# Rebuilding the rotary stage of a hybrid encoder layer: columns by halves, folded norm weights, squares on ScalarE, the key norm as the exponential's scale

### What does this kernel compute?

```python
  h = rms_norm(x, mix_norm); u = h @ w_in       # columns: fourier 512 | q 8x64 | k 2x64 | v 2x64

def gqa_attention(q, k, v, q_norm, k_norm):     # S = 2048 positions, heads of 64
    q = rms_norm(q.reshape(b, s, 8, 64), q_norm)      # norm of every head by itself
    k = rms_norm(k.reshape(b, s, 2, 64), k_norm)
    q = apply_axial_rope(q, tables); k = apply_axial_rope(k, tables)
    scores = q . k / sqrt(64)                         # 4 query heads share a key head
    p = softmax(scores); return p @ v

def rotate(x, cos, sin):                         # done on columns 0:32 (row) and 32:64 (column) of a head
    x1, x2 = x[..., :16], x[..., 16:]
    return concat([x1 * c - x2 * s, x1 * s + x2 * c])
```

### What was edited?

The rotary stage does the same arithmetic in another layout and on other engines:

- The columns of w_in for q and k are reordered on the host, so that all first halves of the rotated pairs come ahead of all second halves (`_rotary_order`: half, head, axis, 16). The sine product then reads the two halves in reverse order. qT and kT2 get each head back as half, axis, 16, the same for q and k.
- The norm weights are multiplied into the tables by POOL once for each sequence (four products of 1024 columns; `gain_mul` goes). Tables, operand buffers and product buffers move in the arena; the tables now lie where the Fourier matrices were, and SP loads them once the last even transform is done (s_dE) instead of after line 584's products.
- The squares go from DVE to ACT (`square_heads`); DVE keeps the two reductions (8 heads, 2 heads).
- The inverse roots go from ACT (Ln, Exp) to POOL: two small scalar instructions and two powers of -0.5, of 8 and 2 columns (`head_root`). For k the 1/8 of the softmax is taken in: 1/sqrt(sum + 64 eps) is (1/8)/sqrt(sum/64 + eps).
- The key norm is not multiplied into k. It is kept in rk (one column for each key tile and key head), and is the exponential's scale, a per-partition operand in the place of the constant 0.125. So the sum for k goes straight to krot, twice.
- The copy of qT goes from DVE to ACT. The operand buffers and bank pairs are three instead of two, the banks for transposes two instead of four, and PE runs two projections ahead.
- w_out's second half is loaded by POOL after the last tile, since a product buffer lies in its place.

```diff
-                sp.wait_ge(s_wf, (s + 1) * 32)
-                sp.dma_start(out=cos_t, in_=cos_d.rearrange("p (t f) -> p t f", t=NT)).then_inc(s_rope, 16)
-                sp.dma_start(out=sin_t, in_=sin_d.rearrange("p (t f) -> p t f", t=NT)).then_inc(s_rope, 16)
+                sp.wait_ge(s_dE, (s + 1) * 8)
+                sp.dma_start(out=cos_k, in_=cos_d.rearrange("p (t f) -> p t f", t=NT)).then_inc(s_rope, 16)
+                sp.dma_start(out=sin_k, in_=sin_d.rearrange("p (t f) -> p t f", t=NT)).then_inc(s_rope, 16)
...
-                pool.dma_start(out=wout_a, in_=wout_d[512:1024, :].rearrange("(c p) f -> p c f", p=128)).then_inc(s_wouta, 16)
-                def gain_mul(T):
...
+                for j, (dst, raw) in enumerate(((cos_q, cos_k), (sin_q, sin_k), (cos_k, cos_k), (sin_k, sin_k))):
+                    if j >= 2:
+                        pool.wait_ge(s_tab, s * 4 + j - 1)
+                    pool.tensor_tensor(out=dst, in0=raw, in1=gqk[:, (0, 2, 1, 3)[j], :].unsqueeze(1).broadcast_to([128, NT, 64]),
+                                       op=ALU.mult).then_inc(s_tab, 1)
...
                 def sin_mul(T):
                     n = s * NT + T
-                    pool.wait_ge(s_qg, n + 1)
-                    pool.wait_ge(s_rope, (s + 1) * 32)
+                    pool.wait_ge(s_kvev, n + 1)
                     if T >= 2:
-                        pool.wait_ge(s_qadd, n - 1)
-                    for f in range(2):
...
+                        pool.wait_ge(s_qadd, 3 * (n - 1))
+                    for c0, heads, tab in ((0, 8, sin_q), (512, 2, sin_k)):
+                        w = heads * 64
+                        qsrc = qkb[T % 3][:, c0:c0 + w].rearrange("p (f h d) -> p f h d", f=2, h=heads)[:, ::-1, :, :]
+                        sinb = tab[:, T, :].rearrange("p (f d) -> p f d", f=2).unsqueeze(2).broadcast_to([128, 2, heads, 32])
+                        tdst = t2b[T % 2][:, c0:c0 + w].rearrange("p (f h d) -> p f h d", f=2, h=heads)
                         pool.tensor_tensor(out=tdst, in0=qsrc, in1=sinb, op=ALU.mult).then_inc(s_qs, 1)
...
+                def head_root(T):
+                    n = s * NT + T
+                    pool.wait_ge(s_qss, n + 1)
+                    pool.tensor_scalar(out=qv[T % 2][:, 0:8], in0=qss[T % 2][:, 0:8], scalar1=1.0 / 64, scalar2=EPS,
+                                       op0=ALU.mult, op1=ALU.add)
+                    pool.tensor_scalar(out=qv[T % 2][:, 8:10], in0=qss[T % 2][:, 8:10], scalar1=64.0 * EPS, scalar2=1.0,
+                                       op0=ALU.add, op1=ALU.mult).then_inc(s_qv, 1)
+                    pool.wait_ge(s_qv, n + 1)
+                    if T >= 2:
+                        pool.wait_ge(s_rot, n - 1)
+                    pool.tensor_tensor(out=qr[T % 2][:], in0=qv[T % 2][:, 0:8], in1=nhalf[:, 0:8], op=ALU.pow)
...
+                    pool.tensor_tensor(out=rk[:, T, :], in0=qv[T % 2][:, 8:10], in1=nhalf[:, 0:2], op=ALU.pow).then_inc(s_qr, 1)
+
                 for T in range(NT):
-                    if T + 1 < NT:
-                        gain_mul(T + 1)
                     sin_mul(T)
+                    head_root(T)
...
+                pool.dma_start(out=wout_a, in_=wout_d[512:1024, :].rearrange("(c p) f -> p c f", p=128)).then_inc(s_wouta, 16)
...
                 project(0)
+                project(1)
                 for T in range(NT):
-                    if T + 1 < NT:
-                        project(T + 1)
+                    if T + 2 < NT:
+                        project(T + 2)
                     turn(T)
...
+                def square_heads(T):
+                    n = s * NT + T
+                    act.wait_ge(s_kvev, n + 1)
                     if T >= 2:
                         act.wait_ge(s_rot, n - 1)
+                    act.activation(out=t1b[T % 2], in_=qkb[T % 3], func=AF.Square).then_inc(s_qsq, 1)
...
-                first(0)
+                copy(0)
+                square_heads(0)
+                copy(1)
                 for T in range(NT):
                     if T + 1 < NT:
-                        first(T + 1)
-                    second(T)
+                        square_heads(T + 1)
+                    if T + 2 < NT:
+                        copy(T + 2)
+                    evac(T)
...
-                    act.activation(out=PT[i % 3][:], in_=pp[i % 2][:, :], func=AF.Exp, scale=0.125).then_inc(s_pt, 1)
+                    act.activation(out=PT[i % 3][:], in_=pp[i % 2][:, :], func=AF.Exp, scale=rk[:, kc, kv:kv + 1]).then_inc(s_pt, 1)
...
+                def finish(T):
                     n = s * NT + T
+                    t1, t2 = t1b[T % 2], t2b[T % 2]
+                    dve.wait_ge(s_qc, 2 * n + 2)
                     dve.wait_ge(s_qs, 2 * n + 2)
+                    dve.tensor_tensor(out=t1[:, 0:512], in0=t1[:, 0:512], in1=t2[:, 0:512], op=ALU.add).then_inc(s_qadd, 1)
                     if T >= 2:
                         dve.wait_ge(s_qtp, n - 1)
                     for dup in range(2):
+                        dve.tensor_tensor(out=krot[T % 2][:, :, dup, :].rearrange("p h (f d) -> p f h d", f=2),
+                                          in0=t1[:, 512:640].rearrange("p (f h d) -> p f h d", f=2, h=2),
+                                          in1=t2[:, 512:640].rearrange("p (f h d) -> p f h d", f=2, h=2),
+                                          op=ALU.add).then_inc(s_qadd, 1)
+                    dve.wait_ge(s_qadd, 3 * n + 1)
+                    dve.wait_ge(s_qr, n + 1)
...
+                sums(0)
                 for T in range(NT):
+                    rotate(T)
                     if T + 1 < NT:
-                        first(T + 1)
-                    second(T)
+                        sums(T + 1)
+                    finish(T)
```

More of the change, by code:

```diff
@@ L134, in build_program @@
         win_q = aview(0, 8 * KB).rearrange("p (c f) -> p c f", c=8)
[L135 to L138 removed]
+        qkb = [aview(8 * KB + j * 2560, 2560, F32) for j in range(3)]
+        t1b = [aview(15 * KB + 512 + j * 2560, 2560, F32) for j in range(2)]
+        qrot = [aview(20 * KB + 512 + j * KB, KB) for j in range(2)]
+        krot = [aview(22 * KB + 512 + j * 512, 512).rearrange("p (k d f) -> p k d f", k=2, d=2) for j in range(2)]
+        table = lambda o: aview(o * KB, 4 * KB, F32).rearrange("p (t f) -> p t f", t=NT)
+        cos_q, sin_q, cos_k, sin_k = table(60), table(64), table(68), table(72)
+        t2b = [aview(76 * KB + j * 2560, 2560, F32) for j in range(2)]
         qT = aview(24 * KB, 16 * KB).rearrange("p (c t) -> p c t", c=4)
@@ L775, in qkv, with copy @@
             def qkv(s):
-                def first(T):
+                def copy(T):
                     n = s * NT + T
-                    if T >= 2:
-                        act.wait_ge(s_qs, 2 * n - 2)
-                        act.wait_ge(s_qc, n - 1)
+                    if T >= 3:
+                        act.wait_ge(s_qs, 2 * n - 4)
+                        act.wait_ge(s_qc, 2 * n - 4)
                     elif T == 0:
                         act.wait_ge(s_wf, (s + 1) * 32)
+                    b0 = (T % 3) * 2
@@ L792, in first @@
-                    act.wait_ge(s_qln, n + 1)
+                def square_heads(T):
+                    n = s * NT + T
+                    act.wait_ge(s_kvev, n + 1)
                     if T >= 2:
                         act.wait_ge(s_rot, n - 1)
-                    act.activation(out=qr[T % 2][:, 0:10], in_=ql[T % 2][:, 0:10], func=AF.Exp, scale=-0.5).then_inc(s_qr, 1)
-                def second(T):
+                    act.activation(out=t1b[T % 2], in_=qkb[T % 3], func=AF.Square).then_inc(s_qsq, 1)
@@ L971, in second @@
[L971 to L977 removed]
+                        dve.wait_ge(s_qv, n - 1)
@@ new lines, in sums, with rotate @@
+                    dve.tensor_reduce(out=qss[T % 2][:, 0:8], in_=t1b[T % 2][:, 0:512].rearrange("p (f h d) -> p h f d", f=2, h=8),
+                                      axis=AX.XY, op=ALU.add)
+                    dve.tensor_reduce(out=qss[T % 2][:, 8:10], in_=t1b[T % 2][:, 512:640].rearrange("p (f h d) -> p h f d", f=2, h=2),
+                                      axis=AX.XY, op=ALU.add).then_inc(s_qss, 1)
+                def rotate(T):
+                    n = s * NT + T
+                    t1, t2 = t1b[T % 2], t2b[T % 2]
+                    dve.wait_ge(s_qss, n + 1)
+                    for c0, heads, tab in ((0, 8, cos_q), (512, 2, cos_k)):
+                        w = heads * 64
+                        cosb = tab[:, T, :].rearrange("p (f d) -> p f d", f=2).unsqueeze(2).broadcast_to([128, 2, heads, 32])
+                        dve.tensor_tensor(out=t1[:, c0:c0 + w].rearrange("p (f h d) -> p f h d", f=2, h=heads),
+                                          in0=qkb[T % 3][:, c0:c0 + w].rearrange("p (f h d) -> p f h d", f=2, h=heads),
+                                          in1=cosb, op=ALU.mult).then_inc(s_qc, 1)
```

139 lines of the change are left out of this document (54 added, 85 removed).

### What did one profiled run look like?

How to read it: one execution, slowest core, us unless ns; L and a number is a source line. 1 busy time by engine, 2 the same in 40 slices (tenths; PEclk the granted TensorE clock), 3 DMA queues, 4 the chain that set the end, 5 groups by cost and what they waited for, 6 DMA issues and landing times.

```text
span 3192.5 us, 38793 instructions; the slowest of 8 cores (3185.0 to 3192.5 us)
## 1 busy us (share of the span) xinstructions
PE 2778.2 (87%) x13005; PEld 1192.0 (37%) x13258; DVE 1490.4 (47%) x1894; ACT 1018.7 (32%) x1465; POOL 244.4 (8%) x256
## 2 busy tenths in 40 slices
PE   6999998833599999999989999987436998999998
PEld 2444444411222244444434444443222223444443
DVE  3444344533355654444644334445334556444445
ACT  3211133111499731112421111331116997211122
POOL 1000000022200000000000000001221001000000
PEclk9999998966799999999999999999668999999999
DMA  8233304300100205223353222131001002052211
GB/s 180 35 46 40 40 1 86 49 5 0 15 1 1 40 1 73 35 34 77 100 120 49 36 36 40 21 79 40 1 0 16 1 1 40 1 80 36 32 39 79
DMA packets 84412, 128.36 MB, mean 40 GB/s; under 512 B 12032, under 2 KB 59264, under 8 KB 84224
## 3 DMA queue, kind: packets, MB, share of 16 engines
q0 software_dynamic: 70256, 77.21, 17.8%
q1 hardware_dynamic: 13968, 48.67, 4.8%
HBM read 186.29 MB, written 16.78 MB: 64 GB/s over the span
## 4 chain that ended last, share of the span: by engine, by line
PE 84%; DVE 5%; issue 4%; POOL 2%; ACT 2%; DMA 1%; DVEq 0%; POOLq 0%; SPq 0%; ACTq 0%
PE pp L492 19%; PE pp L467 19%; PE pp L473 19%; PE pp L657 8%; PE pp L641 6%; PE pp L599 3%; POOL arena L398 2%; PE pp L584 2%; PE pp L440 1%; PE pp L669 1%; PE pp L604 1%; PE pp L524 1%; PE pp L529 1%; DVE arena L979 1%; PE pp L573 1%
## 5 line engine op out<-in xcount | busy, mean ns | idle before, releaser
L467 PE MATMUL pp<-hm,arena 128*128 128x512 bf16 x2750 | 664.1, 381 | 27.9 <-ACT hm L703 14.5
L879 DVE TENSOR_TENSOR arena<-pp,arena 128x512 bf16<-128x512 f32 x352 | 243.2, 691 | 928.7 <-PE pp L473 903.4
L473 PE MATMUL pp<-hm,arena 128*128 128x512 bf16 (+1 forms) x2772 | 663.0, 380 | 2.3
L492 PE MATMUL pp<-arena 128*128 128x512 bf16 (+1 forms) x2749 | 649.5, 380 | 9.1 <-DVE x_sb L896 4.3
L715 ACT ACTIVATE arena<-pp 128x512 f32<-128x512 f32 x352 | 209.9, 597 | 1322.3 <-PE pp L467 1319.0
L896 DVE SCALAR_TENSOR_TENSOR x_sb<-pp,x_sb 128x512 f32<-128x512 f32 x768 | 522.7, 691 | 124.9 <-PE pp L492 116.7
L818 ACT ACTIVATE arena<-pp 128x1024 bf16<-128x1024 f32 x512 | 471.7, 1075 | 6.7 <-PE pp L641 6.2
L467 PEld LDWEIGHTS pp<-hm,arena 128*128 128x128 bf16 (+1 forms) x2816 | 273.4, 98 | 357.6 <-issue 39.4
L492 PEld LDWEIGHTS pp<-arena 128*128 128x128 bf16 (+1 forms) x2816 | 271.4, 97 | 357.0 <-issue 67.2
L473 PEld LDWEIGHTS pp<-hm,arena 128*128 128x128 bf16 (+1 forms) x2816 | 276.7, 98 | 332.5 <-issue 3.3
L1012 DVE RECIPROCAL arena<-pp 64x512 f32<-64x512 f32 x64 | 214.7, 3354 | 230.4 <-PE pp L657 229.4
(11 more groups left out here) (94 smaller groups left out, 1405.5 us busy)
## 6 DMA issues: line engine op xcount, KB each, us to landing
arena<-ffn_w_gate POOLq DMA_DIRECT2D x20, 1024.0 KB, 13.0
arena<-ffn_w_up POOLq DMA_DIRECT2D x20, 1024.0 KB, 18.3
arena<-ffn_w_down POOLq DMA_DIRECT2D x20, 1024.0 KB, 10.1
x_sb<-x SPq DMA_DIRECT2D x32, 512.0 KB, 10.5
y<-arena SPq DMA_DIRECT2D x32, 512.0 KB, 3.5
arena<-csmat SPq DMA_DIRECT2D x16, 512.0 KB, 9.5
arena<-w_in POOLq DMA_DIRECT2D x4, 1024.0 KB, 11.9
arena<-w_out POOLq DMA_DIRECT2D x4, 1024.0 KB, 14.1
```

The lines of the kernel that those rows point to most:

```text
L467: ins = pe.matmul(bank(gb, fsz), lhsT=wg[b][:, dc, ci * 128:ci * 128 + fsz], rhs=hm[:, dc, tb * 512:(tb + 1) * 512], start=(dc == 0), stop ...
L473: ins = pe.matmul(bank(ub, fsz), lhsT=wu[b][:, dc, ci * 128:ci * 128 + fsz], rhs=hm[:, dc, tb * 512:(tb + 1) * 512], start=(dc == 0), stop ...
L492: ins = pe.matmul(bank(4 + Q % 3), lhsT=actbuf[i % 2][0:fsz, ci, tt * 128:(tt + 1) * 128], rhs=wd[b][0:fsz, ci, dh * 512:(dh + 1) * 512], ...
L879: dve.tensor_tensor(out=actbuf[i % 2][0:fsz, ci, :], in0=bank(1 if U % 2 == 0 else 3, fsz), in1=silubuf[U % 2][0:fsz, :], op=ALU.mult).the ...
```

### How long did it take before?

| | us |
|---|---|
| median of 3 runs of the kernel | 3193.09 (3191.74 to 3488.85) |
| profiled execution, its time | 3195.38 |
| profiled execution, span of the slowest core (core 6) | 3192.5 |
| other cores | 3185.0 to 3190.9 |
| busy in the span: PE / DVE / ACT / POOL | 2778.2 / 1490.4 / 1018.7 / 244.4 |

### What was expected?

The rotary stage was taken as a chain of waits, the sweep as a stream of exponentials. 3195.4 - 235.5 (stages) + 2.6 (table loads) + 28 (exponentials) = 2990.5 us profiled, 2988 for the median, range 2935 to 3060.

### Did it help?

The edit saved 5.3% of the run time.

| | us |
|---|---|
| before / after, medians of the first series | 3192.87 / 3023.7 (3004.07 to 3045.92, 4 runs) |
| ratio to the kernel before, with its 95% interval | 0.9467 (0.9436 to 0.9498) |
| the same in a second series (`after_again`, below) | 3005.7; 0.9398 (0.9371 to 0.9425) |
| profiled execution of the first series | 3004.07, span 3002.5 |
| predicted | 2988 (2935 to 3060) |

The kernel is 5 to 6% faster.

What follows compares the result with a forecast made beforehand.

Steps and rivals of the forecast that it cites:

- a chain of waits: Rotary stage before: engines wait on each other, almost nothing overlaps; 13.67 us a tile, 217.85 and 217.64 us a stage.
- The stage, 100 us: Rotary stage after: first sine at 3.5, fifteen periods 86.3, last tile 9.6, 0.3 to scores; saving 235.5 us for both.
- step (c): Rotary tile: the SBUF port DVE and POOL share holds 5.69 us, idle 0.06; period 5.75 us, set by both.
- Step (a): Rotary tile: latency loop from norm product through transposes, copies, square, reductions and sums to the next norm product, 5.15 us.
- Rival 3: Rotary stage: powers leave the port free, so the loop bounds; 5.15 us, stage 90, 2968 us (2940 with free exponentials); 12%.
- Step (b): Rotary tile on PE: projection and transposes take 5.76 us at 1.2 GHz, 2.95 at 2.4; slow clock just fails to bound.
- Rival 2: Rotary stage: port held from one start to the next, 6.92 us a tile, stage 117.6, 3023 us; 14%.
- Rival 4: Rotary stage half fixed: loop and POOL add instead of overlapping, 8.84 us a tile, stage 150, 3088 us; 5%.
- Rival 5: Attention sweep: TensorE's clock falls and stays down, exponentials start every 1.51 us, 3264 us, slower than before; 4%.
- The edits at nothing: Ahead of and around the stage: table products, table loads, w_out load and qT copy add no time; without cover 10 us a sequence.
- The exponentials: Attention sweep: scale from an SBUF column costs each of 512 exponentials 0.055 us, 28 us in all.
- Rival 1: Attention sweep: the scale operand stops exponentials overlapping, +0.104 us each, 53 us instead of 28, 3013 us; 27%.

Runs made afterwards that it cites:

- after_again: The changed kernel run once more with nothing edited, beside the kernel before: 3002.68 to 3005.79 us in four runs, ratio 0.9398.
- e7: The changed kernel with PE's projection of tile T+2 behind the transposes of T instead of ahead: span 3122.2 us on core 1, stage 158.7 us.
- e8: e5b with POOL's sines behind DVE's norm product of the tile before, and cosines read from PSUM as in e6: median 2911.5 us, ratio 0.9107.
- e6: The changed kernel with DVE's cosine products reading the projection's PSUM banks instead of the SBUF copies: 2997.56 us in one profiled execution.
- e3: The changed kernel with both powers taken from POOL and the roots made on ScalarE by Ln and two Exps: 2981.10 us profiled, ratio 0.9324.
- e1: The kernel before, with only the exponential's scale read from an SBUF column holding 0.125: 3241.24 us profiled, ratio 1.0142.
- e2: The changed kernel with the constant 0.125 back as the exponential's scale, key norm left out of the scores: 2960.94 us profiled, ratio 0.9268.
- e4: The changed kernel with key norm multiplied into k on DVE, constant scale, one POOL scalar instruction and one 10-column power: 2948.26 us profiled, ratio 0.9230.
- e5a: e3 and e4 together on the changed kernel, roots by one Ln and one Exp of 10 columns: 2973.07 us in one profiled execution, stage 104.9.
- e5b: e5a with ScalarE squaring tile T+2 ahead of the copies of tile T's transposes: median 2936.66 us, ratio 0.9190.

### Why was the prediction right, and where it was not?

**The bound before, a chain of waits: right.** e7 puts one link of it back, the late projection at 1.2 GHz, and half of the gain is gone. The other half, from the work that was moved or dropped (gain product, squares, roots, copies), is argued from the timeline; no run splits it.

**The stage, 100 us: the number was right** (98.85 and 99.06), and its terms too: 3.44 us to the first sine (3.5 forecast), 86.30 from the first sine to the sixteenth (86.3; a tile is 5.81 in the middle and 5.40 at the start), 9.11 from there to the scores (9.9). **The reason in step (c) was right only in part:** it has the port full but for 0.06 us and DVE and POOL setting the period together.
- The sine prices held: 1.69 us for both undisturbed (e8) against 1.26 + 0.45. The power of 8 columns is 1.64 undisturbed against 1.84, that of 2 is 0.70 against 0.60: the choice of a price by columns was right. That the trace shows the forecast 1.84 is chance, since 0.20 of it is a wait.
- That DVE's and POOL's instructions on two SBUF inputs exclude each other was right, and the size of a wait as well: a cosine that starts at 689.82 and holds the port for its 0.53 us lets a power go that was issued at 690.16 after 0.19 us, and e6 finds 0.20.
- The assumption in (c) that DVE waits behind a running power was wrong. In after the cosines of lines 995 end at 690.71, on their undisturbed time, though the power of 1.84 us runs from 690.16: the power itself waits 0.20 us to start, and then keeps nobody out. In the stage's first tiles a sum of two SBUF operands begins 0.41 us before a power ends and takes its undisturbed time:

```profile
638.33 1.66 POOL L409 TENSOR_TENSOR qr<-qv,nhalf 128x8 f32<-128x8 f32 x1
...
639.58 0.68 DVE L1004 TENSOR_TENSOR arena<-arena 128x512 f32<-128x512 f32 x1
```

- So the powers' 2.16 us in (c)'s sum of 5.69 are no time of the port; by its other terms the port is held for 3.53 us of a tile, and DVE stands idle for 1.70. The error hardly moved the number, since the powers stand in POOL's own queue anyway, and that queue, not the port, is what is full. Its six instructions take 4.41 us undisturbed (1.69 + 0.19 + 0.19 + 1.64 + 0.70), and waits behind DVE and hops fill the rest of 5.81.
- The two small POOL instructions were taken at 0.19 each from the earlier trace rows; beside DVE they take 0.32 and 0.54, 0.48 us more a tile. My sum counted the time of the port, with DVE's 2.00 us in it; POOL's queue is 4.41 us of its own and 1.40 of waits and hops. That the two come so near each other, 5.75 and 5.81, is partly chance.

**Step (a), the loop of 5.15 us: right**, seen only where POOL is relieved: 4.99 in e3. Rival 3 is this case; its premise, that powers leave the port free, is true, but its conclusion does not follow, since POOL's own queue still takes 5.81. **Step (b)**, that TensorE is not the bound, holds: the clock was 0.87 in the stage, and a projection of the tile shown runs at 2.4 GHz (1.89 us). (Its 2.95 us for the fast clock should be 2.88, half of 5.76; nothing hangs on it.)

**Rival 2 (the port held start to start) is refuted** by the same rows: the sum of line 1004 really begins at 693.20 + 1.24 - 0.69 = 693.75, 0.14 us before the first sine's end (692.63 + 1.26), and tiles take 5.81 and not 6.92. (Its own terms make less: POOL's six come to 4.53, less six overlaps of 0.04 to 4.29 and not 4.46, so 6.75 us a tile and about 3018 us.) **Rival 4** (8.84 us a tile) did not occur. **Rival 5** began, as forecast, with exponentials of 1.11 us behind 0.40 us of waiting, and ended within 10 us, as the clock rose:

```profile
736.38 1.11 ACT L840 ACTIVATE arena<-pp,rk 128x1024 bf16<-128x1024 f32 x1 [0.40 <-PE pp L653]
...
739.34 7.14 ACT L840 ACTIVATE arena<-pp,rk 128x1024 bf16<-128x1024 f32 x7 [0.34 <-PE pp L653]
```

**The edits at nothing: right.** The four table products end at 617.6 us and POOL then waits 17.8 us for the first tile:

```profile
608.29 9.31 POOL L383 TENSOR_TENSOR arena<-arena,gqk_sb 128x1024 f32<-128x1024 f32 x4 [1.54 <-DMA arena<-sin_t]
635.39 1.69 POOL L397 TENSOR_TENSOR arena<-arena 128x512 f32<-128x512 f32 x2 [17.80 <-ACT arena L800]
```

The table load is 1.28 us ahead of each sweep's first exponential, as said.

**The exponentials: the term that was mis-sized.** I took +0.055 us each, 28 us, from a DVE row; they cost +0.084 to 0.090, 43 to 46 us (e1, e2). Rival 1 (+0.104, 53 us) was too dear by 7 to 10 us, I was too cheap by 15 to 18: of its two halves, a longer exponential is true (1.106 shortest, against 1.02), but the overlap with the next stays, for they still start every 1.000 us. A DVE row was no measure for ScalarE, and the rival's bound was nearer to the truth than my value. The Trainium skill (ScalarE: Activation LUTs, What ACT_TABLE_LOAD costs) has about 93 ns for such an operand; the runs agree with 84 to 90. By its 48 us, an estimate, the sum for the profiled execution is 3010.5 (3008 for the median), against 3004.07 measured.

So the profiled execution is 13.6 us above the sum of 2990.5: +15.2 from the exponentials (43.2 by the account above), -2.1 from the stages (237.6 saved against 235.5), and 0.5 left over. The median of the first series, 3023.7, lies 20 us further because of the pairs of cores; that of the second, 3005.7, does not.

### What carries over to other kernels?

Count what an operand does in the place where it is read most: the key norm as a scale saved one small DVE instruction in each of 32 tiles and put 0.085 us on each of 512 exponentials of an engine without slack, and lost. When POOL and DVE both read SBUF, order their work so that no DVE instruction with two SBUF inputs runs beside POOL's long ones, before you take work off both: the two reliefs that each shortened the stage (e3, e4) made it longer together (e5a), and the order with the PSUM inputs took 14 us a stage off (e5b to e8). After a chain is broken, look for the one engine whose queue has no gap, and relieve that; here it was POOL, then the loop, then DVE with POOL's sines in step behind it.

### What did the hardware show that I had not expected?

- POOL's power of -0.5 on float32: 0.70 us for 2 columns, 1.01 for 4, 1.64 for 8, 1.96 for 10. That is nearly 0.16 us a column and 0.38 fixed.
- A power waits to start behind a DVE instruction with two SBUF inputs (1.84 or 1.64 us, after and e6), but DVE's next instruction passes while it runs.
- A DVE product with one input in PSUM costs the same as with both in SBUF (0.87 and 0.89 us for the two cosines, e6 and after), and does not meet POOL's.
- Short instructions wait as long as long ones: two DVE products of 0.49 us together took 1.85 behind a sine (e5a).
- One scale operand from SBUF shows in the duration of an exponential and in their distance alike: 1.02 to 1.11 us alone, 0.915 to 1.000 in the stream.
